# Joint projection of a Fourier and gating encoder from rows with channels on the partitions

## The edit

For groups 0 to 7 of the joint projection the rows come from a new input `xT`, laid out on the host with channels on the partitions, so no transpose is needed. The scale per channel is applied on the loaded block (vector and scalar engine, half each). The norm per row and the shift's product with the projection's weights are applied to the projection's result, as it leaves PSUM. The shift's products (two rows of 512) are computed in the first quarter of pass A1, stored to DRAM and read back onto all partitions. The sums of squares come from the rows of `xA`, read a second time into two new buffers during tiles 0 to 3, squared there by the scalar engine; GpSimd takes the roots 8 blocks at a time. The stage-1 results all leave PSUM through the scalar engine. The ring of load buffers for A2 grows from 6 to 8, and the descriptor scratch of dynamic DMA goes from its default to 8192 bytes to make room.

```diff
-ARENA = O_IDB + 512
+O_ST = O_IDB + 512
+ARENA = O_ST + 8192
...
+def g_on_act(f, m):
+    return f == 0 or m % 2 == 0
...
-    nc = bass.Bass("TRN2", target_bir_lowering=False)
+    nc = bass.Bass("TRN2", target_bir_lowering=False, dynamic_dma_scratch_size=8192)
...
-    RING = {"A1": list(range(8)), "A2": [8, 9, 4, 5, 6, 7]}
+    RING = {"A1": list(range(8)), "A2": [8, 9, 10, 11, 4, 5, 6, 7]}
...
+    def stat_slot(i):
+        return 13 if i % 2 and i < 30 else 12
+    def joint_free(g):
+        return (("mb", 3, 7), ("pb", 3, 7))[g] if g < 2 else ("aq", 0, 4 * g - 5)
...
 # TensorE
+        def joint_quarter(q):
+            for j in range(4):
+                if q == 7 and j == 2:
+                    a_transposes("A2", 8)
+                a_proj("A2", 0, 4 * q + j)
+                if 4 * q + j:
+                    stage1(0, 4 * q + j - 1)
+        def shift_rows():            # in a_quarter, q == 0, j == 2, ahead of a_transposes
+            pe.wait_ge(*at("shiftb"))
+            p = bank("ca")
+            for kc in range(8):
+                ins = pe.matmul(p[0:2, :], lhsT=shiftb[:, kc, :], rhs=w_in_sb[:, 0, kc, :], start=(kc == 0), stop=(kc == 7))
+            ins.then_inc(*up("ca"))
...
             elif T == 3:
-                a_transposes("A2", 0)
                 out_chunk(3, 0)
                 out_chunk(3, 1)
                 for q in range(8):
-                    a_quarter("A2", 0, q)
+                    joint_quarter(q)
...
 # ScalarE
+        def joint_scaled(g, kp):     # kp 1, 3; the vector engine has kp 0, 2
+            if kp == 1:
+                act.wait_ge(*at(*joint_free(g)))
+            i = 4 * g + kp
+            k = a_slot("A2", i)
+            act.wait_ge(*at("x%d" % k, "A2", i))
+            off, seq = a_group("A2", g)
+            for kk in range(2):
+                kc = 2 * kp + kk
+                act.activation(out=hview(off)[:, kc, :], in_=fv(XS[k], 1024)[:, kk * 512:(kk + 1) * 512], func=AF.Copy,
+                               scale=Gtab[:, kc, seq:seq + 1]).then_inc(*up("he_act", ("A2", g), kp, kk))
+        def joint_quarter(q):
+            for j in range(4):
+                if 4 * q + j:
+                    first_stage(0, 4 * q + j - 1)
+                if j in (1, 2):
+                    if q < 7:
+                        joint_scaled(q + 1, 2 * j - 1)
+                    else:
+                        if j == 2:
+                            modulated("A2", 8, *a_group("A2", 8))
+                if q == 6 and j % 2 == 0:
+                    squares("A2", 16 + j // 2)
+        def stat_square(i):          # in tiles 0 to 3, one behind the gates of each step d: i = 8 * T + d
+            k = stat_slot(i)
+            act.wait_ge(*at("x%d" % k, "stat", i))
+            v = fv(XS[k], 1024)
+            act.activation(out=v, in_=v, func=AF.Square, scale=0.03125,
+                           accum_out=st(0, col("A2", i))).then_inc(*up("asq", "A2", i))
...
 # VectorE
+        def joint_evict(m):
+            if m % 8 == 0:
+                dve.wait_ge(*at("srs", m // 8))
+            if m == 0:
+                dve.wait_ge(*at("shift"))
+            dve.wait_ge(*at("aq", 0, m))
+            dve.scalar_tensor_tensor(out=a_buf(m), in0=where["aq", 0, m][:], scalar=st(1, col("A2", m)),
+                                     in1=shift_row(1 + m // 16), op0=ALU.mult, op1=ALU.add).then_inc(*up("aev", 0, m))
...
 # SyncE
+        def joint_quarter(q):
+            for j in range(4):
+                if 4 * q + j:
+                    first_stage(0, 4 * q + j - 1)
+                if j >= 2:
+                    a_loads("A2", 4 * q + 12 + 2 * j)
+        def stat_load(i):
+            if i < 32:
+                load(stat_slot(i), xA.ap()[(16 + i) * 128:(17 + i) * 128, :], ("asq", "A2", i), "stat", i)
+        def shift_fetch():
+            sp.wait_ge(*at(*ends[13]))
+            sp.dma_start(out=fv(XS[13], 1024), in_=dram_ap(shift_d, 0, [[0, 128], [1, 1024]])).then_inc(*up("shift", by=16))
...
+                if T < 4:                               # steps d of tile T
+                    if T == 3 and d == 5:
+                        shift_fetch()
+                    stat_load(8 * T + d + 2)
...
 # host
+        xg = xk[ra[UT:]].reshape(8, 512, 4, 2, 128).transpose(0, 2, 4, 3, 1)
+        m.update({"xA": f(xk[ra]), "xB": f(xk[rb]), "xT": f(xg.reshape(32 * 128, 1024)),
```

More of the change, by code:

```diff
@@ L167, in freed_by @@
     if step == "s1":
-        return (("gev_act", "gev_dve")[key[1] % 2],) + key
+        return ("gev_act" if g_on_act(*key) else "gev_dve",) + key
     if step == "s3":
@@ L177, in freed_by @@
              "kt": "ktab", "sg": "ty", "ma": "sig_a", "mb": "sig_b", "pa": "mpa", "pb": "mpb", "out": "oadd",
-             "gs": "gadd"}[step],) + key
+             "gs": "gadd", "ca": "cav"}[step],) + key
+def g_on_act(f, m):
+    return f == 0 or m % 2 == 0
 def z_on_act(f, blk, g):
@@ L213, in build_program @@
     xB = din("xB", [3 * UT, D])
+    xT = din("xT", [32 * 128, 1024])
     cT = din("cT", [128, 24])
@@ L236, in build_program @@
     E1 = din("E1", [128, 16 * 128 + 64], BF16)
+    shift_d = nc.dram_tensor("shift_d", [2, 512], F32)
     gate_d = nc.dram_tensor("gate_d", [3, D], F32)
@@ L254, in build_program @@
     Gtab = sb("Gtab", [128, 8, 3], F32)
+    shiftb = sb("shiftb", [128, 8, 2], BF16)
     id3_sb = sb("id3_sb", [3, 3], F32)
@@ L260, in build_program @@
     eps_sb = sb("eps_sb", [128, 1], F32)
-    mh_sb = sb("mh_sb", [128, 4], F32)
+    mh_sb = sb("mh_sb", [128, 8], F32)
     bnst = sb("bnst", [128, 4, 6], F32)
@@ L278, in build_program @@
     XS = ([O_XY + 4096 * k for k in range(4)] + [O_Z + 4096 * k for k in range(4)]
-          + [O_Z + 16896 + 4096 * k for k in range(4)])
+          + [O_Z + 16896 + 4096 * k for k in range(4)] + [O_ST, O_ST + 4096])
     Z0 = O_Z
@@ L351, in g_prev @@
         return m - len(G_RING[f])
-    RING = {"A1": list(range(8)), "A2": [8, 9, 4, 5, 6, 7]}
-    ROWBUF = {"A1": (O_XSR, O_Z + 16896), "A2": (O_XSR, XS[10])}
+    RING = {"A1": list(range(8)), "A2": [8, 9, 10, 11, 4, 5, 6, 7]}
+    ROWBUF = {"A1": (O_XSR, O_Z + 16896), "A2": (O_XSR, O_XSR)}
     NG = {"A1": 6, "A2": 9}
@@ L364, in a_rows, with a_end, shift_row @@
             return (xA if i < 16 else xB).ap()[r * 128:(r + 1) * 128, :]
-        r = 16 + i if i < 32 else i - 32
-        return xA.ap()[r * 128:(r + 1) * 128, :] if i < 32 else xB.ap()[4 * 512 + r * 128:4 * 512 + (r + 1) * 128, :]
+        if i < 32:
+            return xT.ap()[i * 128:(i + 1) * 128, :]
+        r = 4 * 512 + (i - 32) * 128
+        return xB.ap()[r:r + 128, :]
+    def a_end(rd, i):
+        if rd == "A1" or i >= 32:
+            return ("xs", rd, i)
+        return (("he_dve", "he_act")[i % 2], (rd, i // 4), i % 4, 1)
+    def stat_slot(i):
+        return 13 if i % 2 and i < 30 else 12
+    def joint_free(g):
+        return (("mb", 3, 7), ("pb", 3, 7))[g] if g < 2 else ("aq", 0, 4 * g - 5)
+    def shift_row(u):
+        return fv(XS[13] + 2048 * (u - 1), 512)
     def a_group(rd, g):
@@ L463, in a_quarter @@
                 if j == 2:
+                    if q == 0:
+                        shift_rows()
                     a_transposes(rd, q + 1)
@@ L778, in a_quarter @@
                 if j == 2:
+                    if q == 0:
+                        act.wait_ge(*at("ca"))
+                        act.activation(out=fv(XS[13], 512)[0:2, :], in_=where["ca",][0:2, :],
+                                       func=AF.Copy).then_inc(*up("cav"))
                     modulated(rd, q + 1, *a_group(rd, q + 1))
@@ L783, in a_quarter @@
                     squares(rd, 2 * q + j // 2 + 5)
+        def joint_scaled(g, kp):
[27 more added lines that the diff above has]
+                           accum_out=st(0, col("A2", i))).then_inc(*up("asq", "A2", i))
         def first_stage(f, m):
-            if m % 2:
+            if not g_on_act(f, m):
                 return
@@ L918, in scalar_program @@
             gates(*((0, d + 1) if d < 7 else (1, 0)))
+            stat_square(d)
         for d in range(8):
@@ L923, in scalar_program @@
                 row_square(2, (0, 1, 1, 2, 3)[d])
+            stat_square(8 + d)
         act.wait_ge(*at("tr", ("T", 2), 1))
@@ L961, in scalar_program @@
                     gates(T, d + 1)
[L962 to L967, removed]
+                if T != 3 and T < NT - 1 and d in (0, 1, 3, 4):
                     row_square(T + 1, (0, 1, 1, 2, 3)[d])
+                if T < 4:
+                    stat_square(8 * T + d)
                 if T == 6 and 2 <= d < 6:
@@ L985, in scalar_program @@
             elif T == 3:
-                modulated("A2", 0, *a_group("A2", 0))
-                squares("A2", 3)
+                joint_scaled(0, 1)
+                joint_scaled(0, 3)
                 out_chunk(3, 0)
-                squares("A2", 4)
                 out_chunk(3, 1)
                 for q in range(8):
-                    a_quarter("A2", 0, q)
```

(81 more changed lines are left out.)

## The computation

```python
def rmsnorm(x, g):
    return x * lax.rsqrt(jnp.mean(x * x, axis=-1, keepdims=True) + EPS) * g

def layer(x, c, ...):                       # d_model 1024, 48 blocks of 128 rows per core
    shift, scale, gate = jnp.split(jax.nn.silu(c) @ w_ada + b_ada, 3, axis=-1)
    h = rmsnorm(x, norm_g) * (1.0 + scale) + shift
    a, ga, u, v, gb, ma, mb = jnp.split(h @ w_in, IN_SPLITS, axis=-1)
    y_a = fourier_branch(a) * silu(ga)      # real part of a 2-D DFT over all positions and 128 channels
    y_b = sgu_branch(u, v) * silu(gb)       # layernorm of v, mixing inside chunks of 128 positions
    merged = sigmoid(ma) * (y_a @ w_pa) + sigmoid(mb) * (y_b @ w_pb)
    return x + gate * (merged @ w_out)      # then rmsnorm(..., final_g)
```

## Baseline

| | |
|---|---|
| time, median of 3 runs | 1230.35 us (1230.35 to 1230.59) |
| profiled execution | 1231.3 us, span 1229.8 us on the slowest core (1223.3 to 1229.8) |
| TensorE busy, of the span | 1188.0 us, 97% |
| VectorE, ScalarE, GpSimd busy | 719.0, 475.1, 305.3 us |
| chain that ended last | PE 87%, DMA 5%, DVE 2%, issue 2%, SP queue 2% |
| transposes (L431) on that chain | 2% |
| moved by DMA | 166.57 MB, mean 135 GB/s |
| one load of a block (xA), 512 KB | 6.3 us from issue to landing |
| one store to Gd, 128 KB | 4.9 us from issue to landing |

### One profiled run, no edit

The page is one execution under the profiler, slowest core; times in us unless marked ns, Lnnn a source line. Parts: engine busy times, 40 slices in busy tenths (PEclk is TensorE's granted clock), DMA queues, the critical chain, the costliest instruction groups (busy, mean ns, idle before and its releaser), DMA issues.

```text
span 1229.8 us, 19227 instructions; the slowest of 8 cores (1223.3 to 1229.8 us)
## 1 busy us (share of the span) xinstructions
PE 1188.0 (97%) x6013; PEld 563.3 (46%) x6128; DVE 719.0 (58%) x1148; ACT 475.1 (39%) x821; POOL 305.3 (25%) x393
## 2 busy tenths in 40 slices
PE   5799999999999999999999999999999999999997
PEld 0254544444444455545444444444444444444443
DVE  0385496565666679858656445554557565455534
ACT  1384332323323378745333234334233332342322
POOL 0132122611221232201612212212217113122111
PEclk9899999999999999999999999999999999999999
DMA  8899896234574469557321513213364324133121
GB/s 276 255 269 176 197 168 184 71 118 140 154 190 137 154 224 299 195 176 155 89 84 69 138 52 103 86 52 103 94 127 114 112 70 137 52 93 96 52 86 69
DMA packets 91264, 166.57 MB, mean 135 GB/s; under 512 B 39834, under 2 KB 52506, under 8 KB 90014
## 3 DMA queue, kind: packets, MB, share of 16 engines
q1 hardware_dynamic: 80750, 138.98, 35.7%
q0 software_dynamic: 9120, 17.96, 9.6%
q10 hardware_dynamic: 1296, 8.40, 2.0%
HBM read 143.41 MB, written 31.47 MB: 142 GB/s over the span
## 4 chain that ended last, share of the span: by engine, by line
PE 87%; DMA 5%; DVE 2%; issue 2%; SPq 2%; ACT 1%; POOL 0%; ACTq 0%; DVEq 0%; POOLq 0%
PE ps L498 42%; PE ps L587 13%; PE ps L523 7%; PE ps L513 7%; PE ps L452 6%; PE ps L487 6%; DMA arena<-w_ada 3%; PE ps L431 2%; DMA arena<-xA 1%; PE ps L459 1%; SPq L1627 1%; PE ps L574 1%; SPq L1711 1%; PE ps L534 1%; DMA Gd<-arena 1%
## 5 line engine op out<-in xcount | busy, mean ns | idle before, releaser
L498 PE MATMUL ps<-arena 128*128 128x512 bf16 x2629 | 596.1, 379 | 3.6 <-ACT arena L829 0.5
L498 PEld LDWEIGHTS ps<-arena 128*128 128x128 bf16 x2688 | 261.9, 98 | 311.6 <-issue 1.8
L1477 POOL TENSOR_TENSOR arena<-arena 128x512 bf16<-128x512 bf16 x84 | 117.5, 1399 | 275.7 <-DVE arena L1157 274.2
L587 PE MATMUL ps<-arena 128*128 128x512 bf16 x755 | 170.1, 379 | 0.7
L1154 DVE TENSOR_TENSOR arena<-ps,arena 128x512 bf16<-128x512 f32 x96 | 66.2, 690 | 167.8 <-PE ps L513 167.8
L869 ACT ACTIVATE arena<-arena 128x1024 bf16<-128x1024 f32 x47 | 49.7, 1057 | 211.3 <-DVE arena L1181 211.2
L1436 POOL TENSOR_TENSOR stat<-stat,eps_sb 128x1 f32<-128x1 f32 (+1 forms) x113 | 31.1, 275 | 400.5 <-ACT arena L869 296.7
L587 PEld LDWEIGHTS ps<-arena 128*128 128x128 bf16 x768 | 75.0, 98 | 90.5 <-issue 0.6
L845 ACT ACTIVATE arena<-ps 128x512 bf16<-128x512 f32 x96 | 57.1, 594 | 143.1 <-PE ps L498 124.5
L1181 DVE TENSOR_TENSOR arena<-ps,arena 128x512 f32<-128x512 f32 x96 | 64.8, 688 | 64.5 <-PE ps L587 64.4
L513 PE MATMUL ps<-arena 128*128 128x512 bf16 x372 | 96.9, 379 | 2.1 <-DVE arena L1139 1.5
(11 more groups left out here) (95 smaller groups left out, 1094.2 us busy)
## 6 DMA issues: line engine op xcount, KB each, us to landing
arena<-xB SPq DMA_DIRECT2D x96, 512.0 KB, 4.7
arena<-xA SPq DMA_DIRECT2D x48, 512.0 KB, 6.3
yu<-arena SPq DMA_DIRECT2D x47, 512.0 KB, 2.9
arena<-w_ada SPq DMA_DIRECT2D x24, 512.0 KB, 4.8
arena<-w_in POOLq DMA_DIRECT2D x9, 1024.0 KB, 14.1
arena<-w_ada ACTq DMA_DIRECT2D x8, 1024.0 KB, 23.7
Gd<-arena SPq DMA_DIRECT2D x48, 128.0 KB, 4.9
arena<-Gd SPq DMA_DIRECT2D x12, 512.0 KB, 8.5
```

Of the source, the lines that this page charges most:

```text
L498: ins = pe.matmul(p[:], lhsT=w_in_sb[:, sec, kc, c * 128:(c + 1) * 128], rhs=hT[:, kc, :], start=(kc == 0), stop=(kc == 7))
L587: ins = pe.matmul(p[:], lhsT=mg(T)[:, d, j * 128:(j + 1) * 128], rhs=w_out_sb[:, d, half * 512:(half + 1) * 512], start=(d == 0), stop=(d ...
L1477: pool.tensor_tensor(out=m, in0=m, in1=sig(d, 1), op=ALU.add).then_inc(*up("mg_pool", T, d))
```

## On the chip

Change in run time: +0.59%.

| | before | after |
|---|---|---|
| time, median of 6 runs | 1230.47 us (1229.94 to 1231.53) | 1236.9 us (1236.17 to 1243.02) |
| ratio after / before | | 1.0059, 95% interval 1.0047 to 1.0071 |
| profiled execution, span of the slowest core | 1231.3 us, 1229.8 us (core 4) | 1236.48 us, 1235.0 us (core 1) |
| TensorE busy | 1188.0 us (97%) | 1185.4 us (96%) |
| moved by DMA | 166.57 MB | 183.86 MB |

The kernel became slower by 0.6%.

A forecast was written before the change was run, and what follows sets the result against it. The joint projection was taken as bound by the tensor engine, and by transfers after the change: 1230.35 - 14.2 (transposes) + 2.5 (shift matmuls) + 3 (late reads, last group) = 1221.6 us; predicted 1221.5, range 1216.5 to 1230 in 8 of 10 cases.

The forecast's parts named there:

- Eight groups of transposes at 1.78 us, 14.2 us off the path: Joint projection, tensor engine: the transposes of eight of nine groups go, 1.78 us each, taking 14.2 us off the path.
- The shift's matmuls at 1.7 to 3.5 us, taken as 2.5: First projection, before the second group's transposes: eight added matmuls at low clock cost 1.7 to 3.5 us, taken as 2.5.
- Scalar engine with room for the squares in tiles 0 to 3: Tiles 0 to 3: the squares move there from the joint projection, as the scalar engine has room.
- Transfers as the new limit, with late reads and the last group at "about 3 us": Joint projection: a quarter's transfers take 8.65 us against 7.78 of matmuls; mostly absorbed, with about 3 us still lost.
- The named way to the other side: Reads queue behind late-freed buffers, quarters take about 10.5 us, tiles 0 to 3 are held up; 1236 us; slower 0.13.

## Review

### Why the prediction was wrong

The prediction was 1221.5 us, faster by about 9 us; the kernel took 1236.9 us against 1230.5.

The main cause: the joint stage (from the end of tile 3's merges to tile 4's first matmul), where 256 transposes were taken out, did not get shorter (92.1 us before, 92.8 after, mean of the cores), since the tensor engine waited 12.0 us there where it had waited for nothing. Most of these waits came from two places in the order of the engines' programs. The sync engine asked for reads two projections (of eight matmuls each) before their buffers came free and held finished results back meanwhile, 25.5 us of standing on the profiled core. And the scalar engine's program had the squares of the ninth group (tile 4's own rows), whose rows are read last, ahead of the scaling of the eighth. The test changed both places in a copy of the changed kernel whose transposing transfers of later tiles were plain copies: the waits fell from 11.1 to 4.4 us, the stage from 92.6 to 83.5 us and the kernel from 1239.2 to 1226.3 us, with every byte kept. The order did its harm on a full queue: with half of each read left out and the order left as it was, the stage took 86.2 us.

Of the 15.3 us between the forecast's sum (1221.6) and the measurement, the joint stage has 11.9 (11.2 less was forecast, 0.7 more was measured, as a mean of the cores), and tiles 0 to 3, for which nothing was forecast, 2.6.

Point by point:

- Eight groups of transposes at 1.78 us, 14.2 us off the path: right as work, but not all of it could be gained. With both orders mended the stage is 83.5 us, of which 4.4 are waits; without them it is 79.1, near 92.1 - 14.2 = 77.9. Most of the other 1.2 us is some 0.15 us per quarter (8.21 from start to start, less 7.78 and a listed wait of 0.28). Most of the waits that stay stand where transposes had stood: 1.54 us for the last merge of tile 3, which the first group's transposes had covered, and 0.2 to 0.3 us ahead of six quarters for the scaling of their group; some 0.8 us stand ahead of the ninth group's transposes. So 8.6 of the 14.2 us were gained, and 9.1 with half of the reads' bytes left out as well. The sum had nothing for what the transposes covered.
- The shift's matmuls at 1.7 to 3.5 us, taken as 2.5: right. They took 3.5 us at half clock (granted clock 0.50 from 60 to 66 us), the transposes behind them then ran partly at full clock, and the start is 2.2 us longer.
- Scalar engine with room for the squares in tiles 0 to 3: room, yes, but its program is in order. On the profiled core the squares waited 30.7 us for their rows ahead of the next gates. The tensor engine waited 1.28 us at tile 2's first output chunk and 0.71 at tile 3's start, where it had not waited on that core before, and tiles 0 to 3 took 2.6 us more. That these waits come from the squares and their reads is argued, not shown: no run took them out.
- Transfers as the new limit, with late reads and the last group at "about 3 us": this is the step that failed. The term came to 12.0 us of waits and some 3 us of lower clock and short pauses. Its reason was wrong too: at the same full DMA share (1.00 to 1.03 from 480 to 510, where the changed kernel had 1.00 to 1.01) the tensor engine ran on when the order was mended, and half of the reads' bytes were then worth only 0.5 us. A quarter's 2.62 MB had been reckoned as 8.65 us, at the 303 GB/s of one window of the kernel before. With the order mended the queue moved 323 to 336 GB/s from 480 to 510; at that rate 2.62 MB are an estimated 7.8 to 8.1 us, no more than the 8.2 us that a quarter took there.
- The named way to the other side, reads waiting in order behind buffers freed late, with quarters of about 10.5 us and 1236 us at the end: the mechanism is what happened, and its chance of 0.13 was too low, since it could be read from the program: the read asked for at j = 3 of a quarter reuses a buffer that is scaled at j = 1 of the next, and the stores stand behind it. That its 1236 us met 1236.9 is in part luck. On the profiled core three of six full quarters took 9.9 to 10.2 us, the others 8.2 to 8.6; the stage grew by 0.7 us only, and 4.8 us came from the start and from tiles 0 to 3. The ninth group's place was not in it.

What misled in the experiments, too: mending one order alone moved the stage by nothing (reads later, 93.4 us against 92.6) or little (ninth group last, 91.4 us), and halving the bytes gave 6.4 us. From these three a shortage of bytes seems shown. The two waits cover each other: a kernel that gets through the first sooner stands longer at the second, 6.21 us ahead of the eighth quarter. Only both together, 9.1 us, told it.

Left open: how much of the 9.1 us is due to the row scaling of the ninth group one projection earlier, which only the runs with both edits had (the wait ahead of its transposes was 2.2 us in the others and 0.8 us there); whether a ring of more than six result buffers, or stores issued by another engine than the reads, would have done as well with the order left; and whether the squares' reads of tiles 0 to 3 can be had for nothing. No run shows any of these.

### What to carry to other kernels

When a stage of a full tensor engine gets shorter, walk each in-order program through the new stage and list what stands behind every wait: where one queue both prefetches and stores, as here, a read asked for before its buffer is free holds up the stores behind it, and on a full queue the stores have no time to make up for it. Ask also what the work that leaves had covered: here 1.54 us of a wait came to light in the place of the first transposes. A full DMA share is no proof of a shortage of bytes, and neither is a gain from halving them. Before believing it, mend the order, and when one mended wait moves no time, look where the wait went and mend both.

### What the runs showed of the hardware

- A store of 128 KB landed 1.7 us after its issue at the least, and in the joint stage of the kernel after, behind reads in the same queue, 7.7 us after it in the median and 11.5 at the most (4.6 and 9.4 in the kernel before). With the reads halved the median was 4.0 us. The Trainium skill, "DMA: Bandwidth & Descriptors", section "Two DMAs through the same engine are not ordered", says that within one queue of a DMA engine descriptors start in order. The 6 us between least and median are in keeping with this, but no run here tells a late start from a share of a busy engine.
- After a wait of 2.16 us the next eight matmuls took 3.50 us, against 1.89 elsewhere; the granted clock of that stretch fell to 0.50, the lower of the two levels (1.2 GHz), and was at 1.00 again within 4 us. Waits of 2.23 and 2.00 us earlier on the same core were followed by matmuls at 1.89 us.
